# Further expert blocks moved ahead of expert 31, whose rows are placed on x in PSUM

### What is the reference?

```python
for l in range(DEPTH):
    last = l == DEPTH - 1
    ...
    if last:
        tokens = h_lat.reshape(n_lat, d)                     # 256 tokens
    else:
        tokens = jnp.concatenate([h_lat.reshape(n_lat, d), h_ctx.reshape(-1, d)], axis=0)   # 512 tokens
    y = _hier_moe(tokens, router_group_w[l], ..., expert_w1[l], expert_w3[l], expert_w2[l])
    x_lat = x_lat + mod_l[5] * y[:n_lat].reshape(b, s_len, d)
    if not last:
        x_ctx = x_ctx + mod_c[5] * y[n_lat:].reshape(x_ctx.shape)
return _rmsnorm(x_lat, final_norm)
```

### What does the change do?

The further blocks are put between expert 30 and expert 31. Expert 31's weights go to the six wide slots, the further blocks' to six ring slots. Expert 31's result isn't sent: a table of zeros and ones (`place`) is made from its rows' token numbers, and TensorE multiplies it with the result, on top of an identity product with x that lies in the same PSUM banks (tiles 0 and 1; in tiles 2 and 3 x is added by VectorE). Its places in y_rows are filled once with zeros at the start of the experts. The other results are read back as chunks of the weight ring, planned behind expert 31's weights, and wait for all sends; the ring slots that they fill are given back to weights once the tiles are turned. The products that spread the gates go into the flow of the tail.

```diff
+        spare = list(islice((slot for slot in slots if slot < SLOTS), 6))
+        spare = [(slot, self.in_slot[slot][-1]) for slot in spare]
+        slots = iter(range(SLOTS, WIDE_SLOTS))
         up(31)
         down(31)
-
-        return [(slot, self.in_slot[slot][-1]) for slot in (next(slots) for _ in range(6))]
+        first, n = len(self.chunks), len(y_tiles)
+        for i, y in enumerate(y_tiles):
+            self.plan_slot(y, (4, BANK), iter([(self.next_slot + SLOTS - n + i) % SLOTS]))
+        self.lodged.update(range(first, first + n))
+        return spare, range(first, first + n)
...
+            for sem, n in self.needs.get(self.issued, ()):
+                sp.wait_ge(sem, n)
...
-def load_results(k, l, y, y_rows):
-
-
-    for sent in k.y_sent:
-        k.nc.sync.wait_ge(sent.sem, sent.n)
-    of_tile = y_rows.rearrange("(i p c h) n -> i p (c h n)", p=P, c=2, h=2)
-    return [k.load("sp", f"y_got{l}_{i}", [(a, of_tile[i])]) for i, a in enumerate(y)]
...
+class LastBlock:
+    BANKS = {0: (0, 2), 1: (4, 6), 2: (5, 7), 3: (1, 3)}
+    def __init__(self, k, n_tiles, y_chunks, rows, y_sb, gather_from, number):
+        self.k, self.n, self.y_chunks, self.number = k, n_tiles, y_chunks, number
+        self.y, self.slots = y_sb[:, 1, :], gather_from[:, 31:32]
+        self.place = rows[:, 1, 0:n_tiles * P]
+        self.minus, self.token = (rows[:, 1, BANK + a:BANK + b] for a, b in ((0, 2 * n_tiles), (2 * n_tiles, 2 * n_tiles + 1)))
+        self.added = {}
+    def table(self, stored):
+        k, v, n = self.k, self.k.nc.vector, 2 * self.n
+        wait_for(v, now(stored))
+        chain(v, k.dve_step, v.tensor_copy(self.token, self.slots))
+        chain(v, k.dve_step, v.tensor_scalar(self.minus, self.number[:, 0:n], -float(SLOT), self.token, ALU.mult, ALU.add))
+        k.sel_made.mark(v.tensor_tensor(
+            self.place.rearrange("p (a s) -> p a s", s=SLOT), self.minus.unsqueeze(2).to_broadcast([P, n, SLOT]),
+            self.number[:, 0:SLOT].unsqueeze(1).to_broadcast([P, n, SLOT]), ALU.is_equal))
+        self.made = now(k.sel_made)
+    def x_first(self, x, i, h):
+        self.k.nc.tensor.matmul(self.k.psum[:, self.BANKS[i][h], :], self.k.ident[:], x[:, i, h * BANK:(h + 1) * BANK],
+                                start=True, stop=False)
+    def add_last(self, *tiles, holder=None):
+        k, pe = self.k, self.k.nc.tensor
+        wait_for(pe, self.made + self.weighed)
+        for i in tiles:
+            for h in range(2):
+                lanes = slice(SLOT * h, SLOT * (h + 1))
+                if holder is not None:
+                    pe.wait_ge(*holder[self.BANKS[i][h]])
+                k.tensor_done.mark(pe.matmul(k.psum[:, self.BANKS[i][h], :], self.place[lanes, i * P:(i + 1) * P],
+                                             self.y[lanes, :], start=i >= T_LAT, stop=True))
+                self.added[i, h] = now(k.tensor_done)
+    def results(self):
+        return self.k.take(self.k.nc.vector, 4, BANK).rearrange("p j n -> p (j n)")
+    def landed(self):
+        _, _, _, slot, _, times = self.k.chunks[self.y_chunks[-1]]
+        return [(self.k.slot_full[slot].sem, 16 * times)]
+    def bank(self, i, h):
+        wait_for(self.k.nc.vector, self.added[i, h])
+        return self.k.psum[:, self.BANKS[i][h], :]
+    def emptied(self, holder, i, h, ins):
+        self.k.dve_evac.mark(ins)
+        holder[self.BANKS[i][h]] = now(self.k.dve_evac)[0]
+    def done(self, *tiles):
+        for i in tiles:
+            self.k.used(self.k.tensor_done.n, self.y_chunks[i])
...
         def add(i):
-            wait_for(dve, now(loaded[i]))
-            chain(dve, k.dve_step, nc.vector.tensor_tensor(one(i), one(i), other(i), ALU.add))
-            chain(dve, k.dve_step, nc.vector.tensor_tensor(one(i), one(i), x[:, i, :], ALU.add))
+            y[i] = last.results()
+            chain(dve, k.dve_step, nc.vector.tensor_tensor(one(i), one(i), y[i][:, D:2 * D], ALU.add))
+            for h in range(2):
+                c = slice(h * BANK, (h + 1) * BANK)
+                last.emptied(flow.holder, i, h, nc.vector.tensor_tensor(one(i)[:, c], one(i)[:, c], last.bank(i, h), ALU.add))
...
-        k.pump_to = k.taken + 6 * 32
+        first_chunk = k.taken
+        k.pump_to = first_chunk + 6 * 31
...
-            work = first_blocks(k, l, work, picks, xg, (gather, gather_block), send, weighed, routed, h_stored, control, control_at, more)
-            further_blocks(k, t, l, more, xg, (gather, gather_block), send, weighed, control, spare, work, by_lane)
-    return y_rows
+            last = LastBlock(k, n_tiles, y_chunks, rows, work[4], gather_from, tables["number"])
+            work, last_expert = first_blocks(k, l, work, picks, xg, (gather, gather_block), send, weighed, routed, h_stored, control,
+                                             control_at, more, x, last)
+            further_blocks(k, t, l, more, xg, (gather, gather_block), send, weighed, control, spare, work, by_lane,
+                           first_chunk + 6 * 32)
+            k.needs[y_chunks[0]] = now(*k.y_sent, k.blank_sent)
+            k.pump_to = None
+            k.pump()
+            last_expert()
...
     def add_pair(i):
-        wait_for(dve, now(loaded[i]))
-        chain(dve, k.dve_step, nc.vector.tensor_tensor(one(i), one(i), other(i), ALU.add))
-
-    def add_to_x(i):
-        k.dve_step.mark(nc.vector.tensor_tensor(x[:, i, :], x[:, i, :], one(i), ALU.add))
-        added[i] = now(k.dve_step)
+        y[i] = last.results()
+        chain(dve, k.dve_step, nc.vector.tensor_tensor(y[i][:, 0:D], y[i][:, 0:D], y[i][:, D:2 * D], ALU.add))
+    def add_x(i):
+        chain(dve, k.dve_step, nc.vector.tensor_tensor(x[:, i, :], x[:, i, :], y[i][:, 0:D], ALU.add))
+    def add_last(i):
+        for h in range(2):
+            c = slice(h * BANK, (h + 1) * BANK)
+            rest = y[i] if i < T_LAT else x[:, i, :]
+            last.emptied(flow.holder, i, h, nc.vector.tensor_tensor(x[:, i, c], rest[:, c], last.bank(i, h), ALU.add))
+            added[i, h] = now(k.dve_evac)
...
+    spread = spread_jobs(k, 1, mods, gates, (0,))
+    add_pair(0)
+    add_last(0)
+    squares(0)
+    add_pair(1)
+    add_last(1)
+    for i in range(2):
+        flow.group(*spread[i], bank=(1, 3)[i])
+    squares(1)
     router.modulate(flow)
+    last.add_last(2, 3, holder=flow.holder)
     parts = scaled_rows(0)
     add_pair(2)
     turn(0, parts)
-    add_to_x(2)
+    last.done(0, 1)
+    for i in range(2, 4):
+        flow.group(*spread[i], bank=(0, 2)[i - 2])
+    add_x(2)
+    add_last(2)
     squares(2)
     add_pair(3)
-    add_to_x(3)
+    add_x(3)
+    add_last(3)
     squares(3)
     parts = scaled_rows(2)
-    return flow, normed, lambda: turn(1, parts), late_loaded
-
-
-def first_blocks(k, l, work, picks, xg, gathers, send, weighed, routed, h_stored, control, control_at, more):
+    def turn_context():
+        turn(1, parts)
+        last.done(2, 3)
...
+                if e == E - 1:
+                    last.x_first(x, which, k0 // 4)
...
+        def last_expert():
+            up(0, E - 1)
+            up(1, E - 1)
+            turn_hid(E - 1)
+            down(E - 1)
         read_count("pe")
-        for e in range(E):
-            if e == E - 1:
-                down(e - 1)
+        for e in range(E - 1):
             if e >= 1:
                 up(0, e)
             early, late = picks.beside(e)
@@ -3290,10 +3409,11 @@
             up(1, e)
             for what in late:
                 pick(*what)
-            if 1 <= e < E - 1:
+            if e >= 1:
                 down(e - 1)
             turn_hid(e)
-        down(E - 1)
+        down(E - 2)
+        return last_expert
...
+            if e == 1:
+                wait_for(dve, blank_at)
...
+        def last_expert():
+            prepare(E - 1)
+            last.table(h_stored)
+            inner(E - 1, [])
+            result(E - 1)
+            last.weighed = now(k.y_made)
+
...
+        wait_for(pool, blank_made)
+        k.blank_sent.mark(send(y_sb[:, 1, :], E - 1), 16)
+        for e in range(E - 1):
...
+    def last_expert():
+        pe_last()
+        dve_last()
+        act_last()
+        last.add_last(0, 1)
+        k.holder = [(k.y_made.sem, k.y_made.n)] * 8
...
+            k.pump_to = last_chunks
+            k.pump()
```

More of the change, by code:

```diff
@@ L24 @@
 from contextlib import ExitStack
+from itertools import islice
 import numpy as np
@@ L109, in __init__ @@
         self.next_slot, self.in_slot = 0, {}
-        self.chunks, self.issued, self.taken, self.used_at, self.held = [], 0, 0, {}, 0
-        self.pump_to, self.free_at = None, {}
+        self.chunks, self.issued, self.taken, self.used_at, self.held, self.lodged = [], 0, 0, {}, 0, set()
+        self.pump_to, self.free_at, self.needs = None, {}, {}
         self.holder, self.ready = None, {}
@@ L292, in used @@
         if chunk is None:
-            while self.held in self.used_at:
```

(130 more changed lines are left out.)

12 lines of the change are left out of this document (6 added, 6 removed).

### What does the profiler show before the change?

The page is one execution under the profiler, slowest core; times in us unless marked ns, Lnnn a source line. Parts: engine busy times, 40 slices in busy tenths (PEclk is TensorE's granted clock), DMA queues, the critical chain, the costliest instruction groups (busy, mean ns, idle before and its releaser), DMA issues. The chain is left out here.

```text
span 2234.1 us, 28085 instructions
## 1 busy us (share of the span) xinstructions
PE 2078.2 (93%) x11520; PEld 1279.8 (57%) x11520; DVE 850.8 (38%) x1754; ACT 344.9 (15%) x818; POOL 163.0 (7%) x191
## 2 busy tenths in 40 slices
PE   7999989999999977998899999997799989989998
PEld 3556536565556534445555555543585468858873
DVE  2266544222222224647322222221578850224245
ACT  2255222000000003017200000000230131021000
POOL 4000000000000001000000000000112200000000
PEclk9999999999999998999899999999899999999999
DMA  9365739999999989123699999997743434434441
GB/s 312 114 266 236 302 146 351 420 421 421 420 421 421 420 342 288 61 102 122 254 421 421 420 420 420 419 420 305 259 124 115 151 119 149 149 126 132 151 168 40
DMA packets 139175, 601.52 MB, mean 269 GB/s; under 512 B 15513, under 2 KB 19297, under 8 KB 83232
## 3 DMA queue, kind: packets, MB, share of 16 engines
q1 hardware_dynamic: 129824, 585.08, 67.2%
q0 software_dynamic: 8240, 11.33, 1.7%
q10 hardware_dynamic: 976, 3.22, 0.4%
HBM read 589.58 MB, written 21.24 MB: 273 GB/s over the span
## 5 line engine op out<-in xcount | busy, mean ns | idle before, releaser
L825 PE MATMUL psum<-h_t,ring 128*128 128x256 f32 (+1 forms) x1424 | 311.3, 381 | 4.5 <-ACT ff_hid L3603 2.3
L825 PEld LDWEIGHTS psum<-h_t,ring 128*128 128x128 f32 (+1 forms) x1424 | 270.2, 190 | 45.4 <-issue 3.6
L3402 PE MATMUL psum<-ring,h_t 128*64 128x256 f32 x2016 | 235.1, 383 | 9.5 <-DMA ring<-in_expert_w_dram 8.1
L3402 PEld LDWEIGHTS psum<-ring,h_t 128*64 128x64 f32 x2016 | 140.6, 137 | 86.4 <-issue 12.8
L3402 PE MATMUL psum<-wide,h_t 128*64 128x256 f32 x1472 | 172.6, 385 | 7.4 <-DMA wide<-in_expert_w_dram 6.6
L3402 PEld LDWEIGHTS psum<-wide,h_t 128*64 128x64 f32 x1472 | 102.9, 138 | 65.7 <-DMA wide<-in_expert_w_dram 9.3
L428 PE MATMUL psum<-ring,h_t 128*128 128x512 f32 (+1 forms) x320 | 121.2, 539 | 2.1 <-DVE dil_v L779 2.0
L2930 PE MATMUL psum<-gates,h_row_tiles 128*128 128x256 f32 (+1 forms) x512 | 104.8, 359 | 1.3 <-DVE gates L2918 1.3
L2930 PEld LDWEIGHTS psum<-gates,h_row_tiles 128*128 128x128 f32 x512 | 85.6, 190 | 20.4 <-issue 10.4
L2958 DVE TENSOR_SCALAR h_t<-psum,lane_mods 128x128 f32<-128x128 f32 x120 | 43.7, 406 | 139.4 <-PE psum L2930 139.4
L428 PEld LDWEIGHTS psum<-ring,h_t 128*128 128x128 f32 x320 | 57.8, 193 | 62.7 <-issue 58.9
(11 more groups left out here) (718 smaller groups left out, 2828.2 us busy)
## 6 DMA issues: line engine op xcount, KB each, us to landing
ring<-in_expert_w_dram SPq DMA_DIRECT2D x182, 1024.0 KB, 21.8
wide<-in_expert_w_dram SPq DMA_DIRECT2D x138, 1024.0 KB, 22.8
ring<-in_ada_w_dram SPq DMA_DIRECT2D x40, 1024.0 KB, 9.7
ring<-in_w_in_dram SPq DMA_DIRECT2D x30, 1024.0 KB, 5.6
wide_last<-in_expert_w_dram SPq DMA_DIRECT2D x22, 1024.0 KB, 23.5
gates<-in_expert_w_dram SPq DMA_DIRECT2D x19, 1024.0 KB, 26.4
ring<-in_diff_w_in_dram SPq DMA_DIRECT2D x12, 1024.0 KB, 19.6
ring<-in_w_gate_dram SPq DMA_DIRECT2D x12, 1024.0 KB, 5.1
```

The lines of the kernel that those rows point to most:

```text
L825: mm = k.nc.tensor.matmul(banks[i][0:h, 0:n_rhs], w[:, j, b:b + h], rhs(k0 + j), start=(k0 + j == 0), stop=(k0 + j == k_tiles - 1))
L3402: mm = nc.tensor.matmul(bank[64 * half:64 * half + SLOT, 0:256], xt[:, k0 + j, :], w[:, j, 256 * half:256 * half + 256], start=(k0 + j == ...
```

### What were the times without the change?

| | |
|---|---|
| measured time, median of 3 | 2234.78 us (2234.39 to 2235.01) |
| the profiled execution: its span on the core | 2234.1 us, 0.3 us under the fastest of the three |
| PE busy | 2078.2 us, 93% |
| DVE busy | 850.8 us, 38% |
| DMA | 601.52 MB, mean 269 GB/s |

### What was predicted before the run?

Each expert layer's end was taken to set the time: layer 0 gives 10.2 - 4 - 1.8 - 1.3 = 3.1 us, layer 1 9.9 - 4 - 1.8 - 0.3 = 3.8, hidden join 1 to 2 more; forecast 2227 us, range 2221 to 2234.

### Did it help?

New time over old: 1.0073, so slower.

The changed kernel takes 2250.02 us (median of 4, 2249.61 to 2251.26) against 2234.75 us: the ratio is 1.0073, 95% interval 1.006 to 1.0085. It is slower by 15.3 us; a gain of 7.8 us was forecast. One execution of one experiment (each product of x twice) took 3154.86 us with a mean granted clock of 0.651; it moves that run's median by less than 0.2 us.

What follows compares the result with a forecast made beforehand.

Steps and rivals of the forecast that it cites:

- The gain at the tails: End of each expert layer: leaving out the last block's send and reload removes 10.2 us in layer 0, 9.9 in layer 1.
- I count 4 us net in layer 0 and 4 us in layer 1: Join before expert 31: its wait, less TensorE's usual short gap between blocks, costs 4 us in each layer.
- 0.45 us each: Expert 31, TensorE: four identity products of x per layer at 0.45 us each cost 1.8 us a layer.
- adds in halves and shared ScalarE: Layer tails: gate copies sharing ScalarE with squares cost about 1 us in layer 0; half adds from PSUM 0.3 a layer.
- The strongest other side: Join costs 8 us a layer as expert 31's weights issue late; late projection weights stall TensorE: 2240 us; slower 0.08.

### Why was the prediction wrong?

The measured outcome is 15.3 us slower, 2250.02 for 2234.75 us. The main cause is the place of the branches and the join: put between two blocks they stop TensorE for 9.95 us in layer 0 and 8.02 us in layer 1, and that order alone, put into the kernel before, made it 2254.04 us. What was gained at the end of each layer was paid for there, and two further costs came on top: the products of x, 8 us, and a clash of PSUM banks, 9.2 us.

- **The gain at the tails: right.** Forecast were 10.2 us in layer 0 and 9.9 us in layer 1 for leaving out the last send and reload. Layer 0's first add moved from 10.2 us behind the last result to 0.03 us, layer 1's from 9.9 to 0.04.
- **"I count 4 us net in layer 0 and 4 us in layer 1" for the join: the step that failed.** The idle time of TensorE grew by 8.6 us in layer 0 and 7.4 us in layer 1, and behind it the granted clock was 0.50, which is 1.2 GHz, for 3.6 and 4.1 us: the first product of x took 2.05 and 2.04 us for 1.13, the first 16 matmul records of expert 31 2.76 and 2.97 us for 1.95. The 4 us came from rows at a time when no weights were moving (0 GB/s from 1555.7 to 1558 us; 375 GB/s behind expert 30 in the changed kernel). In layer 1 it isn't the join: with expert 31 ahead of the join TensorE still idled 7.63 us and the kernel took 2244.33 us; with products that nobody reads put behind the jump and ahead of the join, 8.93 us of idle time lay in front of them; and with the section of further blocks left out in layer 1 the idle time fell to 1.26 us and the time to 2241.06 us. What lies in that idle time is a transfer of instructions, 16 KB, behind the jump over the seven blocks that don't run (that it is TensorE's is argued from the times, since the trace doesn't name the engine). It started 2.3 us after the last product in the kernel before, with empty queues, and 4.9 us after in the changed kernel, beside expert 31's weights. The kernel before with the next weights moved ahead of its own jump showed what the traffic does: 5.1 us to the block, 7.3 for 4.5 us from result to the end of the join, and 2242.26 us in all. In layer 0 the stop has a second part: TensorE idled 4.0 us before products that stood behind the jump and ahead of the join, and the join then lasts until the further block's send has landed, at 829.1 us. Without the join, with expert 31 ahead of it, TensorE still idled 3.10 and 4.50 us there, at two transfers of 16 KB. The Trainium skill, Runtime: NRT & Kernel Launch, "Instruction fetch mechanics", says that a taken branch to a target outside the two pages held makes the engine fetch that page by DMA before it goes on. The traces agree with it: there are transfers of 16,384 bytes on an instruction queue, and TensorE stands idle with no wait to show.
- **"0.45 us each" for the products of x: half of what they cost.** The row that it was taken from has 32 matmul records in 14.31 us, and the profile shows two records for one product of x; one product of 512 columns takes 1.0 us with its weight load (eight more of them cost 8.25 us). So 4 us a layer, not 1.8.
- **Not seen at all: PSUM banks.** Tile 3 of the placed rows lay in bank 1, which the first projection of the next mixer needs, and VectorE emptied it late. That cost 4.4 us of waiting and a restart at 1.2 GHz; moving tile 3 to banks 4 and 6, and the turned rows to banks 0 to 3, gave back 9.2 us (2240.86 us). The 1.3 us forecast for adds in halves and shared ScalarE didn't show: layer 0's scaled rows stood 1.9 us late, no more than its first add did.
- **The strongest other side** was given as 2240 us by late issue of expert 31's weights and late projection weights, a chance of 0.08. The sign and the size of the stop, about 8 us a layer, were right, both causes were wrong: expert 31's weights were all issued by 807 us in layer 0 and 1541 us in layer 1, and no wait for them or for the projection's stands in the trace.

The sum in the profile: +12.1 and +11.6 us at expert 31, -10.2 and -9.8 us at the two tails, +5.6 us up to the start of the first projection, where 4.4 us are the wait for the bank, and +3.5 us for two stretches at 1.2 GHz behind it, from 866.6 and from 902 us. That makes 12.8 of the 14.1 us by which the profiled spans differ.

The forecast missed by 23.1 us. The terms that the runs measured come to about that: 8.0 us of idle time beyond the 8 counted, 3.7 us at 1.2 GHz behind it, 4.4 us for the products of x and 9.2 us for the bank, less the 1.3 us that didn't show, 24.0 us in all.

With banks, products and early adds mended the kernel takes 2234.28 us, the same as before (1.0003, 0.9994 to 1.0013), with the join still between the blocks. With the section of further blocks left out in layer 1 as well it takes 2233.82 us, where 7 to 9 us less were expected: expert 30's rows then arrive after TensorE is done with expert 31. No version was faster than the kernel before.

### What carries over to other kernels?

Branches over unrolled code belong where every engine waits anyway and the DMA queues are empty, such as beside the last send; between two blocks that stream weights the same jump and join added 8.6 and 7.4 us of idle TensorE here. Before work is moved off a tail, ask what hid behind the tail's wait, and price it under the traffic of its new place. A result that stays in PSUM for a later add is a bank taken from whoever comes next: look up the banks of the next products first.

### What did the runs show of the hardware?

- Instruction transfers after a jump start later beside weight transfers: 2.3 us from TensorE's last product to the first 16 KB block with empty queues, 4.9 to 5.1 us at 375 to 401 GB/s; expert 31's products followed 2.5 to 3.1 us behind the block. VectorE was back 6 us sooner than TensorE after the same branches (1552.25 against 1558.21 us); a further block has 6 operations of VectorE and 90 matmul records of TensorE in layer 0.
- An indirect send whose landing took 2.9 us with empty queues took 7.1 us beside weights, the last sends ahead of layer 1's join in the two kernels.
- After 10 and 8 us without products TensorE was granted half its clock for the first 3.6 us from 829.97 us on and the first 4.1 us from 1560.00 us on, both at 0.50 (1.2 GHz). After 1.26 us without products, with the section left out, the first product ran at full clock (1.10 us).
- A float32 product of 512 columns with the identity shows as two matmul records and costs 1.0 us (eight more of them: 8.25 us).
